# Final norm and output of a transformer stack: transposes before the norm's factor is known

### What is the reference?

```python
def rmsnorm(x, g):
    xf = x.astype(jnp.float32)
    y = xf * lax.rsqrt(jnp.mean(xf * xf, axis=-1, keepdims=True) + NORM_EPS) * g.astype(jnp.float32)
    return y.astype(x.dtype)
...
        u = rmsnorm(h, norm_ffn_g[l]) @ ffn_w1[l]          # [512, 4096]
        h = h + (jnp.square(jax.nn.relu(u)) @ ffn_w2[l]).astype(h.dtype)
    return rmsnorm(h, norm_final_g)                        # [512, 1024]
```

### Which lines change?

`fo` now holds x times the norm's weight, without the token's factor. ScalarE makes each tile of it in the last down projection, right behind the tile's square. Tiles 0 and 1 are transposed after the projection's second group, 2 and 3 after the third (16 transposes, to banks 4 to 7), 4 to 7 after the last group, to the banks of the projection that are free again. The square sums are formed by four products with `acc` as the stationary side and one column of ones, so that token t's sum stands on partition t: root and reciprocal work on 128x4. This factor is one scalar for each partition of the transposed blocks, and enters in the copy out of PSUM: ScalarE copies the left half of each row block, VectorE the right half. `fo` moves from 16 to 64 KiB of the arena, as the last stage reads `hh` and `hl` in the first 64.

```diff
@@ -231,7 +231,7 @@
     stx = at("stx", 92, [P, 16])
     mjunk = at("mjunk", 73, [P, D])
 
-    fo = at("fo", 16, [P, ND, T])
+    fo = at("fo", 64, [P, ND, T])
 
     ps = [ctx.enter_context(nc.psum_tensor(f"ps{i}", [P, T], F32)) for i in range(8)]
 
@@ -494,6 +494,8 @@
             if st.name == "l1_u":
                 pe_b(pe, p.c)
             pe_attn_slot(pe, after_group(st, p.c))
+            if st.name == "ffn_down1" and p.c in (1, 2):
+                pe_turn_out(pe, (2 * p.c - 2, 2 * p.c - 1), range(4))
         run_groups(pe, st, body)
 
     def pe_norm(pe, n):
@@ -564,6 +566,8 @@
                         nc.scalar.activation(xh[:, bass.ds(t, 1)], x[:, bass.ds(t, 1)], ACT.Copy,
                                              scale=gaincol(st, t)).then_inc(acted, 1)
                     nc.scalar.activation(sq[:, mt:mt + 1], x[:, bass.ds(t, 1)], ACT.Square).then_inc(squared, 1)
+                    if st.nosplit:
+                        nc.scalar.activation(fo[:, t], x[:, t], ACT.Copy, scale=col(0, G_OUT + t)).then_inc(s("late_copied"), 1)
                 elif st.kind == "gelusq":
                     nc.scalar.activation(dest[:, bass.ds(t, 1)], tmp[:, mt:mt + 1, 0:T], fn).then_inc(acted, 1)
                     act.wait_ge(acted, p.i * 2 + (st.a0 + 2 * p.c + mt + 3))
@@ -2207,35 +2211,53 @@
             dve_stage(dve, G[f"ffn_down{h}"])
 
 
+    FIN = stages["ffn_down1"]
+    LATER = [2 * ((FIN.g0 + 2 + tt // 2) % 2) + tt % 2 for tt in range(4)]
+    rout = small[:, 4:8]
+
+    def pe_turn_out(pe, ts, tts):
+
+        for t in ts:
+            pe.wait_ge(s("late_copied"), 8 + t + 1)
+            for tt in tts:
+                bank = 4 + tt if t < 4 else LATER[tt]
+                last = nc.tensor.transpose(ps[bank][:, t % 4 * P:t % 4 * P + P], fo[:, t, tt * P:tt * P + P], ident[:])
+        return last
+
     def pe_final(pe):
-        pe_norm(pe, final_norm)
-        for c in range(4):
-            for half in range(2):
-                n_ = 2 * c + half
-                if n_ >= 4:
-                    pe.wait_ge(s("late_copied"), 8 + n_ - 3)
-                if n_ < 2:
-                    pe.wait_ge(s("late_tiles"), 8 + 4 * half + 4)
-                for k in range(4):
-                    last = nc.tensor.transpose(ps[4 + n_ % 4][:, k * P:k * P + P], fo[:, 4 * half + k, c * P:c * P + P], ident[:])
-                last.then_inc(s("late_turned"), 1)
+        pe.wait_ge(evac, (FIN.g0 + 2) * 2 + 6)
+        pe_turn_out(pe, (4, 5), (0, 1))
+        pe.wait_ge(evac, (FIN.g0 + 3) * 2 + 6)
+        pe_turn_out(pe, (4, 5), (2,))
+        pe_turn_out(pe, (6, 7), (0, 1, 2)).then_inc(s("late_turned"), 1)
+        pe.wait_ge(pooled, final_norm[0])
+        for tt in range(4):
+            last = nc.tensor.matmul(ps[LATER[3]][:, tt:tt + 1], acc[:, tt * P:tt * P + P], ones[:, 0:1], start=True, stop=True)
+        last.then_inc(s("late_turned"), 1)
+        pe.wait_ge(s("late_copied"), 17)
+        pe_turn_out(pe, range(4, 8), (3,)).then_inc(s("late_turned"), 1)
+
+    def act_final(act):
+        act.wait_ge(s("late_turned"), 18)
+        act.activation(rout, ps[LATER[3]][:, 0:4], ACT.Sqrt, scale=1.0 / D, bias=small[:, 0:1]).then_inc(s("late_copied"), 1)
+        act.wait_ge(s("late_tiles"), 9)
+        for tt in range(4):
+            act.activation(xtok[:, tt, 0:T], ps[4 + tt][:], ACT.Copy, scale=rout[:, tt:tt + 1]).then_inc(s("late_copied"), 1)
 
     def dve_final(dve):
-        dve_norm(dve, final_norm)
-        for t in range(ND):
-            nc.vector.scalar_tensor_tensor(out=fo[:, t], in0=x[:, t], scalar=col(0, G_OUT + t), in1=rs[:],
-                                           op0=ALU.mult, op1=ALU.mult).then_inc(s("late_tiles"), 1)
-
-    def act_final(act):
-        act_norm(act, final_norm)
-        for n_ in range(8):
-            act.wait_ge(s("late_turned"), 16 + n_ + 1)
-            nc.scalar.activation(xtok[:, n_ // 2, n_ % 2 * T:n_ % 2 * T + T], ps[4 + n_ % 4][:], ACT.Copy).then_inc(s("late_copied"), 1)
+        dve.wait_ge(s("late_copied"), 17)
+        nc.vector.reciprocal(rout, rout).then_inc(s("late_tiles"), 1)
+        dve.wait_ge(s("late_tiles"), 9)
+        for tt in range(4):
+            if tt == 3:
+                dve.wait_ge(s("late_turned"), 19)
+            nc.vector.tensor_scalar(xtok[:, tt, T:D], ps[LATER[tt]][:], rout[:, tt:tt + 1], None, ALU.mult).then_inc(s("late_tiles"), 1)
 
     def sp_final(sp):
         o = out[0].rearrange("(c p) d -> p c d", p=P)
         for c in range(4):
-            sp.wait_ge(s("late_copied"), 8 + 2 * c + 2)
+            sp.wait_ge(s("late_copied"), 17 + c + 1)
+            sp.wait_ge(s("late_tiles"), 9 + c + 1)
             sp.dma_start(o[:, c], xtok[:, c]).then_inc(s("out_stored"), 16)
         sp.wait_ge(s("out_stored"), 64)
```

### Where does the old version spend its time?

One profiled execution on the slowest core, in us unless ns is written; L12 is line 12 of the kernel. 1 busy time (PEld: TensorE's weight loads), 2 busy tenths in 40 slices (PEclk: granted clock), 3 DMA queues, 4 the chain that ended last, 5 costly groups with the idle time before them and its releaser, 6 DMA issues. The chain is left out here.

```text
span 3630.2 us, 52790 instructions
## 1 busy us (share of the span) xinstructions
PE 3498.9 (96%) x22046; PEld 2874.0 (79%) x22046; DVE 1819.1 (50%) x2092; ACT 1151.4 (32%) x1356; POOL 480.0 (13%) x436
## 2 busy tenths in 40 slices
PE   6999999999999999999999999999999998999998
PEld 5578888888888888886688888887778996768886
DVE  7655243453435553436653345554785554455342
ACT  3632123432222231223532233233652222332122
POOL 1111011020110020111011012000340110111011
PEclk9999999999999999999999999999999998999998
DMA  3223232233232333233133223333222114213231
GB/s 125 61 87 104 93 102 95 82 97 100 93 104 86 101 93 104 93 102 99 45 106 104 93 93 105 111 122 99 87 72 63 33 39 153 82 51 100 93 104 58
DMA packets 314090, 329.62 MB, mean 91 GB/s; under 512 B 22834, under 2 KB 305461, under 8 KB 313397
## 3 DMA queue, kind: packets, MB, share of 16 engines
q1 hardware_dynamic: 307141, 303.39, 26.4%
q0 software_dynamic: 4464, 19.40, 1.6%
q10 hardware_dynamic: 2304, 4.20, 0.3%
HBM read 312.28 MB, written 14.68 MB: 90 GB/s over the span
## 5 line engine op out<-in xcount | busy, mean ns | idle before, releaser
L478 PE MATMUL ps<-xh,wh 128*128 128x512 f32 x2360 | 936.2, 397 | 26.8 <-DVE wl L419 23.4
L478 PE MATMUL ps<-xl,wh 128*128 128x512 f32 x2360 | 923.0, 391 | 0.0
L478 PE MATMUL ps<-xh,wl 128*128 128x512 f32 x2360 | 922.6, 391 | 0.0
L419 DVE TENSOR_TENSOR wl<-raw,wh 128x2048 fp32r<-128x2048 f32 (+2 forms) x287 | 642.5, 2239 | 461.9 <-ACT wh L414 461.4
L414 ACT ACTIVATE wh<-raw 128x2048 fp32r<-128x2048 f32 (+2 forms) x287 | 527.1, 1837 | 712.9 <-PE ps L478 678.1
L478 PEld LDWEIGHTS ps<-xh,wh 128*128 128x128 f32 x2360 | 446.1, 189 | 134.7 <-issue 38.3
L478 PEld LDWEIGHTS ps<-xl,wh 128*128 128x128 f32 x2360 | 446.2, 189 | 97.1 <-issue 5.5
L478 PEld LDWEIGHTS ps<-xh,wl 128*128 128x128 f32 x2360 | 445.6, 189 | 93.8
L478 PE MATMUL ps<-hh,wh 128*128 128x512 f32 x1280 | 498.3, 389 | 1.1 <-DVE wl L419 0.8
L478 PE MATMUL ps<-hl,wh 128*128 128x512 f32 x1280 | 498.0, 389 | 0.0
L478 PE MATMUL ps<-hh,wl 128*128 128x512 f32 x1280 | 498.0, 389 | 0.0
(11 more groups left out here) (410 smaller groups left out, 3766.7 us busy)
## 6 DMA issues: line engine op xcount, KB each, us to landing
raw<-in_mlp_w SPq DMA_DIRECT2D x128, 1024.0 KB, 5.2
raw<-in_ffn_w SPq DMA_DIRECT2D x32, 1024.0 KB, 5.4
raw<-in_w_in SPq DMA_DIRECT2D x31, 1024.0 KB, 5.3
raw<-in_a_w_in SPq DMA_DIRECT2D x20, 1024.0 KB, 5.1
raw<-in_c_w_in SPq DMA_DIRECT2D x12, 1024.0 KB, 5.1
raw<-in_a_w_out SPq DMA_DIRECT2D x16, 640.0 KB, 4.1
raw<-in_b_w_in SPq DMA_DIRECT2D x8, 1024.0 KB, 5.3
raw<-in_xa_wkv SPq DMA_DIRECT2D x8, 1024.0 KB, 5.3
```

What stands on the lines that cost most here:

```text
L419: nc.vector.tensor_tensor(wl[:, p.slot(su), 0:n], raw[:, p.slot(su), 0:n], wh[:, p.slot(su), 0:n], ALU.subtract).then_inc(lower, 1)
L478: last = nc.tensor.matmul(banks[mt][:, 0:st.n], wt[at_, slot, k, mt * P:mt * P + P], ops[oi][at_, kk, 0:st.n], start=k == 0 and su == 0 an ...
```

### What were the times without the change?

| | before |
|---|---|
| median of three runs | 3629.59 us |
| profiled execution, its time / its span | 3631.98 / 3630.2 us |
| TensorE busy | 3498.9 us (96%) |
| VectorE busy | 1819.1 us (50%) |
| ScalarE busy | 1151.4 us (32%) |
| GpSimd busy | 480.0 us (13%) |
| mean granted TensorE clock | 0.985 of full |
| last big product starts / ends | 3604.82 / 3605.21 us |
| span after it | 25.0 us |

### What was expected?

The prediction took TensorE to bound the last projection and a serial 25 us tail to follow. Its terms, 10.9 - 2.9 + 0.4 = 8.4 us gained, gave 3621.2 us against 3629.6, range 3618.8 to 3623.8 us.

### Did it help?

The kernel needs nearly the same time, 0.29% less.

| | before | after |
|---|---|---|
| median of nine runs, one chip | 3628.22 us | 3618.89 us |
| lowest to highest | 3626.75 to 3633.52 | 3615.92 to 3621.67 |
| ratio, 95% interval | | 0.9971 [0.9961, 0.9981] |
| profiled execution, its time / its span | 3631.98 / 3630.2 us | 3620.17 / 3618.2 us |
| last projection, first to last group's adding | 65.28 us | 67.10 us |

A forecast was written before the change was run, and what follows sets the result against it.

The forecast's parts named there:

- the tail is serial: After the last down projection's last product: 25 us with one engine working at a time; whatever leaves it is gained in full.
- the projection is bound by TensorE: Last down projection: TensorE never idle, 22.00 us of work in 22.00 us; whatever enters is paid in full.
- ScalarE's added scalings: Behind the last big product: added copies, 0.6 us each, let the last three transposes end after 3.8 us, inside 4.1.
- the stores' rate is the limit at the end: End of the tail: 2.1 MB at 400 GB/s needs 5.2 us, about 7.0 us instead of 7.4, 0.4 us gained.
- the way to the first store: Tail, from the square sums' product to the first store: 2.5 us left of 13.4, which removes 10.9 us.
- the early transposes: In the last down projection: 16 transposes at 0.18 us each, 2.9 us paid.
- this possibility: In the projection: the 16 transposes cost somewhat less than 2.9 us if they run quicker at full clock than in the tail.
- the clock falls in the projection: Short transposes between groups lower TensorE's clock; one 21.8 us group takes twice as long, about 3643 us; slower: chance 0.03.

### Why was the prediction right in direction and its size off?

The main cause of the gain is the serial tail. From the product of the square sums to the first store it was 13.44 us and is 3.24 us. On that way stood, one after another, a product of 512 columns, root and reciprocal over 128x512, eight scalings, and the first transposes and copies. Two parts carry the gain, each shown by undoing it alone. The narrow factor (root and reciprocal over 128x4 in place of 128x512) is worth 3.7 us: with the wide one put back alone, the tail grew from 14.39 to 18.12 us. The tiles that are scaled and turned before the factor is known are worth 7.2 us: with scalings and transposes put back behind the factor, it grew to 21.62 us. Together that is 11.0 us, and the tail became 10.56 us shorter (24.95 to 14.39 us), so the two nearly add. Against it stands a price of 1.82 us for 16 transposes between the groups of the projection.

**Right: the tail is serial and the projection is bound by TensorE.** The forecast took whatever leaves the tail as gained in full, and whatever enters the projection as paid in full. The square sums' product begins 4.16 us after the last group's adding in place of 4.14, and nothing hid the wide reciprocal when it was put back. ScalarE's added scalings, which feed the transposes behind the last product, did not delay it: the last three of these ended 3.7 us after the last big product, where 3.8 was forecast and the 4.1 us of the square sums was the limit.

**Right: the stores' rate is the limit at the end.** From the first store to the end, 7.0 us was forecast and 6.99 measured. With all copies out of PSUM on ScalarE, in place of two engines, the last copy came 2.0 us later and the end 0.46 us. The stores moved 388 to 423 GB/s in the slices between their first and last. The Trainium skill, DMA: Bandwidth & Descriptors, section "Where 436 GB/s comes from", puts the ceiling of the 16 SBUF ports at 435 GB/s, and this trace keeps just below it. By that figure the 2.1 MB would take 4.8 us, an estimate; the traces show about 5.2. The same section gives some 358 GB/s for each core, half of what an HBM stack gives to two, as what binds between HBM and SBUF. These stores go to HBM from one core and run above it, so here the measurement decides.

**Mis-sized: the way to the first store.** The narrow products, root and reciprocal and one pair of copies were put at 2.5 us and took 3.24, so 10.2 us left that way in place of 10.9. The narrow products are most of it: four one-column products were put at 1.2 us and took 1.86. The wide product of the kernel before and the four narrow ones after it, weight loads (PEld) alone:

```profile
3609.39 0.50 PEld L502 LDWEIGHTS ps<-acc,ones 128*128 128x128 f32 x2 [4.61 <-POOL acc L598]
...
3607.97 1.78 PEld L2235 LDWEIGHTS ps<-ones,acc 128*128 128x128 f32 x8 [0.71 <-POOL acc L602]
```

One fp32 product was two instructions, each with a weight load of 0.25 us at a granted clock of 0.50; four products are eight loads. Of the 1.86 us, weight loads fill 1.78: the cost is in loading `acc`, not in the column that streams by.

**Mis-sized: the early transposes.** They were put at 0.18 us each, 2.9 us, from the 28 transposes at the end of the kernel before; in the projection they cost 0.11 us each, 1.82 us. The stretch of those 28 shows a mean granted clock of 0.64, and the projection runs at 1.00:

```profile
3621.00:3626.20 5.20, 5.06 (x28) 4.83 (x28) 0.00 (x1) 3.22 (x6) 0.00 (x0) 0.64 0.42 169
```

The prediction named this possibility and didn't put it into the sum. The two misses are opposite, so the sum held by luck in part: 8.4 us forecast, and 10.56 - 1.82 = 8.74 us in the profiles.

**Refuted: the clock falls in the projection.** The strongest case for a slower kernel was that short transposes between the groups lower TensorE's clock, which would have given 3643 us. The granted clock was 1.00 from 3540 to 3583 us, where both sets of eight transposes lie, and 1.00 through the last group behind them.

**Wrong: the range.** The forecast was 3621.2 us, with a range from 3618.8 to 3623.8. The measured median is 3618.89 us, and the ratio, laid on the 3628.22 us of the kernel before on the same chip, gives 3617.7, below the range (its interval, 3614.1 to 3621.3, still holds the forecast). A gain of over 0.2% was given 0.79; 0.29% was measured, with an interval from 0.19 to 0.39. Of the 3.5 us between 3621.2 and 3617.7, 1.4 lie in the start: the forecast stood on 3629.59 us, a median of three, and nine runs gave 3628.22. Another 0.3 us lies in the sum, 8.74 in place of 8.4. In it the 16 early transposes are the term that was furthest off, 2.9 us for 1.82, partly offset by the way to the first store. The last 1.8 us no row shows.

So two things failed: the transposes' price was taken from a stretch at a lower clock, and the range reached only 2.4 us below the forecast, which is less than the start and the scatter of the whole kernel came to. The nine runs of the changed kernel lie between 3615.92 and 3621.67 us, and two profiles of it were already 5.1 us apart before the last projection began. Timed again beside the kernel before, on one chip, the change gave 8.2 us and a ratio of 0.9978 [0.9969, 0.9987]. The 1.8 us are inside this scatter, and no row shows a gain of the change there.

### What carries over to other kernels?

A norm whose factor is a scalar for each row can be applied last, in the copy out of PSUM, and the sums then belong on the partitions: 128x4 in place of 128x512 took the root and the reciprocal from 4.0 to 0.4 us here. Work that doesn't need the factor should be done before it is known, but not on the engine that bounds the stage before. Behind the last product of the kernel before TensorE was idle for 4.18 us. With all the transposes placed there that the change had moved into the projection for 1.82 us, the square sums' product began 4.17 us after the last adding in place of 4.16: there they were free. Price an instruction at the granted clock of the stretch that it moves to (0.11 us for a transpose at 1.00, 0.18 at a mean of 0.64), and count the weight loads of an fp32 product, not only its columns. Before a range is set on a gain of a few us, look at how far apart executions of one kernel lie: 5.8 us here.

### What did the hardware show that was not expected?

The same eight instructions of the narrow products took 1.86 and 1.87 us in the two profiles of the changed kernel and 1.05 us in both of the kernel that turns all tiles late, behind the last product. Clock by stretch of the latter, first profile: the transposes behind the last product, the narrow products, the last transposes.

```profile
3597.90:3602.10 4.20, 3.30 (x29) 2.82 (x26) 1.28 (x2) 2.38 (x4) 2.55 (x2) 1.00 0.00 0
3602.10:3603.20 1.10, 1.05 (x8) 0.97 (x8) 0.00 (x0) 0.00 (x0) 0.00 (x0) 1.00 0.00 0
3603.50:3604.70 1.20, 1.11 (x4) 0.71 (x4) 1.15 (x3) 0.97 (x2) 0.00 (x0) 0.50 0.00 0
```

In the 4.1 us ahead of the narrow products TensorE was busy for 1.94 us in the changed kernel, and the clock of the narrow products was 0.50; it was busy for 3.30 us in the other, and the clock was still 1.00, that is, 2.4 in place of 1.2 GHz. Filling an idle gap of TensorE with work that was to be done anyway made the work behind it 0.8 us shorter. The last transposes, 0.35 us behind the narrow products, stand at 0.50 in both. These four profiles are two of each kernel. The kernel in which ScalarE makes all the copies turns early too and took 1.87 us; the one that turns all its tiles behind the factor, with TensorE idle in that time, took 1.84.

The clock also falls at different places in different executions of one kernel: over the same 952 products of the RWKV part one execution of the changed kernel had 0.95 and took 34.54 us, another had 1.00 and took 31.60. The Trainium skill, TensorE: Matmul & The Clock Gate, section "Part 1: The HAM clock gate (the "warmup" mystery)", says that the chip judges TensorE's activity in windows that run on freely and don't start with the kernel, so that one kernel sees different changes of clock from run to run. By that rule a part of these 2.9 us would come from where such windows fell. The runs agree in part only: ahead of the lower clock stands a stop of TensorE of 1.2 us, for which the profile names no cause, and with this stop but a clock of 1.00 the same products took 33.40 us in a third execution, of the kernel that turns late. No run here sets the windows' place on purpose.
